# S5 input products in two joint groups of four row groups and four banks, with two smaller reorderings

## What was changed

The four S5 input drives of a step stand in two pairs: 0 and 1 behind half tile 5, 2 and 3 behind half tile 12 (before: 5, 7, 10 and 14). `DRIVE` gives each drive its two banks and the use of each: drives 0 and 2 take banks 2 and 3, drives 1 and 3 take banks 4 and 7. The turn of v, which also uses bank 7, stands behind half tile 10 instead of 11, and ScalarE copies it at 13 instead of 14, ahead of the gate of branch C. ScalarE's second copy of the probabilities is at 21 instead of 20. VectorE reads the fourth drive ahead of branch C's gate product. In layer 1's first step the low-part products of half tile 2 stand behind the high-part products of half tile 3.

```diff
+DRIVE = (((2, 0), (3, 0)), ((4, 1), (7, 0)), ((2, 1), (3, 1)), ((4, 2), (7, 2)))
...
-            full = [0, 0, SQ, SQ, 1, 9, 8, 1]
-            free = [6, 6, SQ, SQ, 2, 6, 5, 2]
+            full = [0, 0, 2, 2, 3, 9, 8, 3]
+            free = [6, 6, 2, 2, 4, 6, 5, 4]
...
                         if n == 13:
-                            gate("c_g", 0, 0)
-                        if n == 14:
-
-                            act.wait_ge(s.full[7].sem, s.full[7].at(s.full[7].per, ct))
+                            act.wait_ge(s.full[7].sem, s.full[7].at(2, ct))
                             act.wait_ge(s.pv_done.sem, s.pv_done.at(0, ct))
                             act.activation(work[:, 10, :], bank[7][:, :], ACT.Copy).then_inc(s.free[7].sem, 1)
+                            gate("c_g", 0, 0)
...
                         if n == 15:
-                            act.wait_ge(s.full[3].sem, s.full[3].at(SQ, ct))
+                            act.wait_ge(s.full[7].sem, s.full[7].at(3, ct))
                             gate("d_g", 1, 0)
-                        if n in (18, 20, 22):
-                            p_copy((n - 18) // 2)
+                        if n in (18, 21, 22):
+                            p_copy((18, 21, 22).index(n))
...
-                        for i in range(2):
-                            is_free(2 + i, q)
+                        for b, use in DRIVE[q]:
+                            is_free(b, use)
                         for i, u in enumerate((u_d, u_swap)):
                             row = 32 * ((q + 2 * i) % SQ)
-                            fill(2 + i, pe.matmul(bank[2 + i][:, :], s5_w[row:row + 32, i, :], u[row:row + 32, :],
-                                                  start=True, stop=True))
+                            b = DRIVE[q][i][0]
+                            fill(b, pe.matmul(bank[b][:, :], s5_w[row:row + 32, i, :], u[row:row + 32, :],
+                                              start=True, stop=True))
...
                     def s5_outputs():
                         pe.wait_ge(s.x_rot.sem, s.x_rot.at(SQ, ct))
+                        is_free(4, 3)
...
                         if g == 0:
-                            is_free(7, 1)
+                            is_free(7, 3)
...
                         unit_copied(pe, s, "v", ct)
-                        is_free(7, 0)
+                        is_free(7, 1)
...
-                    for q, at in enumerate((EARLY + 2 if first else 5, 7, 10, 14)):
+                    for q, at in enumerate((EARLY + 2 if first else 5, EARLY + 2 if first else 5, 12, 12)):
                         put(at, s5_drive, q)
...
-                    put(11, v_turn)
+                    put(10, v_turn)
...
-
-                        lo_ready(n, ct)
-                        for j in range(KH):
-                            ...
-                        mm.then_inc(s.mm_done.sem, 1)
+                        if begun and not first and n == 2:
+                            continue
+
+                        for m in (2, 3) if begun and not first and n == 3 else (n,):
+                            lo_ready(m, ct)
+                            for j in range(KH):
+                                k, w = m % 2 * KH + j, slice(P * j, P * (j + 1))
+                                mm = pe.matmul(o, w_lo[:, m % NHL, w], op_hi[k], start=False, stop=k == KT - 1)
+                                ...
+                            mm.then_inc(s.mm_done.sem, 1)
...
                 def s5_in(q):
-                    dve.wait_ge(s.full[2].sem, s.full[2].at(q + 1, ct))
-                    dve.wait_ge(s.full[3].sem, s.full[3].at(q + 1, ct))
-                    bu_re, bu_im = (bank[2 + i][:, :].rearrange("p (a b) -> p a b", a=4) for i in range(2))
+                    banks = [b for b, _ in DRIVE[q]]
+                    for b, use in DRIVE[q]:
+                        dve.wait_ge(s.full[b].sem, s.full[b].at(use + 1, ct))
+                    if q == 3:
+                        s.free[7].local += 1
+                    bu_re, bu_im = (bank[b][:, :].rearrange("p (a b) -> p a b", a=4) for b in banks)
...
                 s5_out(2)
+                s5_in(3)
                 own(silu2(0, "c_g", gx[:, 0, :]), s.own)
                 own(stt(y_out(2), xc, 0.25, gx[:, 0, :], MUL, MUL), s.gate_used[0])
-                s5_in(3)
                 s5_scan(3)
```

More of the change, by code:

```diff
@@ L1186, in step @@
                         mm.then_inc(s.hi_used.sem, 1)
-                        lo_ready(n, ct)
-                        for j in range(KH):
[L1190 to L1193, removed]
-                        mm.then_inc(s.mm_done.sem, 1)
+                        if begun and not first and n == 2:
[5 more added lines that the diff above has]
+                                mm = pe.matmul(o, w_lo[:, m % NHL, w], op_hi[k], start=False, stop=k == KT - 1)
+                                if j == 0:
+                                    mm.then_inc(s.raw_used.sem, 1)
+                            mm.then_inc(s.mm_done.sem, 1)
                         for part in between[n]:
@@ L1304, in dve_step @@
                 line.enter(ct, *counted)
-                for b, before in ((1, 5), (4, 1), (5, 1), (6, 1), (7, 1)):
+                for b, before in ((1, 5), (4, 1), (5, 1), (6, 1)):
                     s.free[b].local = before
@@ L1400, in s5_in @@
                     own(tt(w_re, w_re, t_, ADD), s.own)
-                    own(tt(w_im, bu_im, cos, MUL), s.free[3])
-                    own(tt(t_, bu_re, sin, MUL), s.free[2])
+                    own(tt(w_im, bu_im, cos, MUL), s.free[banks[1]])
+                    own(tt(t_, bu_re, sin, MUL), s.free[banks[0]])
                     own(tt(w_im, w_im, t_, SUB), s.own)
@@ L1439, in score_max @@
                         if t == ST - 1 and h == 1:
-                            dve.wait_ge(s.full[7].sem, s.full[7].at(1, ct))
+                            dve.wait_ge(s.full[7].sem, s.full[7].at(2, ct))
                         line(dve.memset(spare[:, :], 0.0), s.own)
```

## The program it belongs to

```python
def s5_branch(u, ...):                       # u (1, 512, 512): 32 groups of 16 channels
    ...
    bu_re = jnp.einsum('bsgc,gpc->bsgp', ug, bb_re)     # 64 complex states a group
    bu_im = jnp.einsum('bsgc,gpc->bsgp', ug, bb_im)
    _, _, x_re, x_im = lax.associative_scan(complex_combine, (a_re, a_im, bu_re, bu_im), axis=1)
    y = jnp.einsum('gcp,bsgp->bsgc', c_re, x_re) - jnp.einsum('gcp,bsgp->bsgc', c_im, x_im)
    ...

def reference(x, ...):                       # x (1, 512, 2048), float32
    for l in range(2):
        h = x * (1.0 + scale[:, None]) + shift[:, None]
        proj = h @ w_in[l]                   # 2048 x 6144
        ...                                  # branches A, B (attention), C (RG-LRU), D (S5)
        y = jnp.concatenate([y_a, y_b, y_c, y_d], axis=-1) @ w_out[l]
        x = layer_norm(ALPHA * x + (1.0 + gate[:, None]) * y, ln_g[l], ln_b[l])
    return x
```

## The kernel as it stood

| What | Value |
|---|---|
| median of 3 runs | 1738.55 us (1732.32 to 1742.79) |
| profiled execution, its own time | 1737.83 us |
| span of the profiled execution | 1736.0 us |
| mean granted TensorE clock | 0.986 of full speed |
| PE busy | 1675.8 us (97%) |
| DVE busy | 1163.6 us (67%) |
| ACT busy | 752.7 us (43%) |
| share of the chain that ended last: PE, DMA, DVE | 87%, 6%, 4% |

### Profiler output for the unedited kernel

How to read it: one execution, slowest core, us unless ns; L and a number is a source line. 1 busy time by engine, 2 the same in 40 slices (tenths; PEclk the granted TensorE clock), 3 DMA queues, 4 the chain that set the end, 5 groups by cost and what they waited for, 6 DMA issues and landing times.

```text
span 1736.0 us, 22888 instructions
## 1 busy us (share of the span) xinstructions
PE 1675.8 (97%) x7696; PEld 1271.2 (73%) x7696; DVE 1163.6 (67%) x2325; ACT 752.7 (43%) x988; POOL 179.7 (10%) x245
## 2 busy tenths in 40 slices
PE   5889999999999999999999999999999999999996
PEld 0346777778777777778887777777877777777885
DVE  1438975884796589558866783687378468733758
ACT  1326545454554555421127554644545464442112
POOL 2001111111111111000001111111111111100000
PEclk9899999999999999999999999999999999999998
DMA  9998899889989988967748887888988888875524
GB/s 365 341 315 217 201 234 250 220 202 246 231 216 231 235 217 190 222 259 263 235 158 200 195 200 179 201 201 188 219 190 201 195 202 194 185 191 210 194 97 116
DMA packets 317297, 373.58 MB, mean 215 GB/s; under 512 B 30584, under 2 KB 227536, under 8 KB 314512
## 3 DMA queue, kind: packets, MB, share of 16 engines
q1 hardware_dynamic: 288608, 270.57, 48.6%
q0 software_dynamic: 27936, 101.72, 32.8%
q10 hardware_dynamic: 656, 0.17, 0.0%
HBM read 263.89 MB, written 10.99 MB: 158 GB/s over the span
## 4 chain that ended last, share of the span: by engine, by line
PE 87%; DMA 6%; DVE 4%; ACT 1%; issue 1%; SPq 0%; ACTq 0%; DVEq 0%
PE bank L1226 19%; PE bank L1184 19%; PE bank L1191 18%; PE bank L1185 18%; DMA pro<-in_w_ada 4%; DMA w_lo<-raw 2%; PE bank L1066 2%; PE bank L1213 2%; PE bank L1098 1%; PE bank L1124 1%; DVE y_t L1561 1%; PE bank L914 1%; PE bank L1112 1%; PE bank L965 1%; PE bank L1074 1%
## 5 line engine op out<-in xcount | busy, mean ns | idle before, releaser
L1184 PE MATMUL bank<-op,w_hi 128*128 128x512 f32 x1456 | 583.0, 400 | 0.2 <-ACT w_hi L668 0.2
L1185 PE MATMUL bank<-op,w_hi 128*128 128x512 f32 x1456 | 568.8, 391 | 0.0
L1191 PE MATMUL bank<-op,w_lo 128*128 128x512 f32 x1456 | 362.4, 391 | 4.7 <-DMA w_lo<-raw 4.5
L668 ACT ACTIVATE w_hi<-raw 128x1024 fp32r<-128x1024 f32 x188 | 199.3, 1060 | 380.0 <-PE bank L1185 232.3
L1184 PEld LDWEIGHTS bank<-op,w_hi 128*128 128x128 f32 x1456 | 273.7, 188 | 90.0 <-issue 33.9
L1191 PEld LDWEIGHTS bank<-op,w_lo 128*128 128x128 f32 x1456 | 272.9, 188 | 65.5 <-DMA w_lo<-raw 9.1
L1185 PEld LDWEIGHTS bank<-op,w_hi 128*128 128x128 f32 x1456 | 273.8, 188 | 56.0 <-issue 1.7
L601 POOL DMA_DIRECT2D w_lo<-raw x190 | 165.6, 872 | 1350.8 <-ACT w_lo L671 1135.5
L671 ACT ACTIVATE w_lo<-raw 128x1024 fp32r<-128x1024 f32 x188 | 198.4, 1055 | 86.3 <-PE bank L1191 84.6
L1226 PE MATMUL bank<-w_hi,op 128*128 128x512 f32 x960 | 232.7, 393 | 2.1 <-ACT op L860 2.1
L1561 DVE SCALAR_TENSOR_TENSOR ada_acc<-ada_in,cond,ada_acc 128x512 f32<-128x512 f32 x225 | 169.1, 752 | 64.2 <-DMA ada_in<-in_w_ada 45.1
(11 more groups left out here) (228 smaller groups left out, 1524.7 us busy)
## 6 DMA issues: line engine op xcount, KB each, us to landing
raw<-in_w_in SPq DMA_DIRECT2D x192, 512.0 KB, 4.5
w_lo<-raw POOLq DMA_DIRECT2D x190, 512.0 KB, 5.2
ada_in<-in_w_ada SPq DMA_DIRECT2D x256, 256.0 KB, 4.7
pro<-in_w_ada SPq DMA_DIRECT2D x32, 1024.0 KB, 10.0
raw<-in_w_out SPq DMA_DIRECT2D x64, 512.0 KB, 4.7
y_t<-in_x SPq DMA_DIRECT2D x2, 2048.0 KB, 13.3
bias_t<-bias_rows_scratch SPq DMA_DIRECT2D x16, 256.0 KB, 7.7
y_t<-in_x SPq DMA_DIRECT2D x4, 1024.0 KB, 8.4
```

The lines of the kernel that those rows point to most:

```text
L668: act.activation(w_hi[:, n % NHL, :], raw[:, n % NRAW, :], ACT.Copy).then_inc(s.hi_done.sem, 1)
L1184: pe.matmul(o, w_hi[:, n % NHL, w], op_hi[k], start=k == 0, stop=False)
L1185: mm = pe.matmul(o, w_hi[:, n % NHL, w], op_lo[k], start=False, stop=False)
L1191: mm = pe.matmul(o, w_lo[:, n % NHL, w], op_hi[k], start=False, stop=k == KT - 1)
```

## Forecast, written ahead of the run

The prediction took TensorE to bound the kernel where the change acts (PE busy 97% of the span): about 1738.5 us, less 20 us for the drives, plus 1.5 us for a tighter step, gives 1720 us, range 1712 to 1733 us.

## Timing with the edit

Change in run time: -0.99%.

The changed kernel took 1721.04 us (median of 6 runs, 1719.38 to 1724.0) against 1737.89 us for the kernel before, run beside it: a ratio of 0.9901, with a 95% interval of 0.9884 to 0.9919. The profiled execution took 1719.88 us, with a span of 1718.1 us and a mean granted clock of 0.982.

The account below looks back on a forecast made before the run.

Parts of the forecast that it names:

- the side forecast: Whole kernel: faster by over 0.5%, chance 0.80; within 0.5% had 0.14 and slower 0.06.
- one saving, 20 us on TensorE: S5 input drives: two groups a step over eight steps, 16 times 1.25 us, make 20 us.
- a joint group: Two S5 input drives at one place, four row groups into four banks: about 1.3 us instead of 2.56 us.
- The inference from four column groups of the S5 outputs to four row groups: S5 outputs: two rounds of four column groups cost 2.12 us, 1.06 us each; four row groups might overlap likewise.
- The terms taken back: Steps of the kernel: 1 to 2 us taken back for a tighter step, 1.5 us in the sum.
- few new waits: PE at the drives and the turn of v: it waited for VectorE at a drive only once, 2.1 us.
- The new order in layer 1's first step: Acts once, on a wait of at most 2 us that may return at half tile 4; counted as nothing.
- ScalarE's copy: Later copy of the probabilities: frees ScalarE, which was said to be off the path; no gain counted.

## Review

### Why the prediction was right

The forecast was 1720 us with a range of 1712 to 1733 us; 1721.04 us was measured, on the side forecast. The sum rested on one saving, 20 us on TensorE, of which it took 1.5 us back.

- **The main cause: four row groups into four banks run side by side.** The forecast said that a joint group would cost about 1.3 us instead of 2.56 us. It costs 1.29 us in the trace (6.73 us between low-part groups less 5.44 us). With the drives apart again and everything else of the change kept, the kernel took 1735.09 us, 0.9966 of the time of the kernel before, against 0.9901 for the whole change. With joint places but only two row groups a group cost 2.15 us and the kernel took 1729.28 us. So two thirds of the 1.27 us that a group saves is the overlap of the row groups (0.86 us), and the rest is the second place in the stream (0.41 us). The inference from four column groups of the S5 outputs to four row groups was sound. That the four different banks are needed for it was not tested.
- **The terms taken back were mis-sized, and nearly cancelled.** The forecast expected few new waits, because PE had waited for VectorE at a drive only once, and took 1.5 us back. But a wait that is absent from the table can be absent by a little. In the kernel before, VectorE's last S5 turn (its last operation is the second row) ended shortly before PE came from a low-part group (first row) to the S5 outputs (last row) of a layer 0 step:

```profile
533.49 1.98 PE L1191 MATMUL bank<-op,w_lo 128*128 128x512 f32 x8
534.00 0.69 DVE L1553 TENSOR_TENSOR work<-work 128x512 f32<-128x512 f32 x1
...
535.40 0.62 PE L1074 MATMUL bank<-y_t,s_w 128*32 x1
```

The turn ended at 534.00 + 0.69 = 534.69 us, 0.71 us before the outputs started at 535.40. In layer 0's two other loop steps it was 0.74 and 0.35 us, in layer 1's four steps 1.8 to 2.3 us. In the changed kernel the same place reads:

```profile
530.09 1.97 PE L1197 MATMUL bank<-op,w_lo 128*128 128x512 f32 x8
...
532.77 0.69 DVE L1562 TENSOR_TENSOR work<-work 128x512 f32<-128x512 f32 x1
...
533.61 0.61 PE L1077 MATMUL bank<-y_t,s_w 128*32 x1 [1.55 <-DVE work L1562]
```

Here the outputs start 0.15 us after the turn's end (533.46 to 533.61), so of the 0.71, 0.74 and 0.35 us before some 0.2 to 0.6 us were slack, by this estimate. PE is there 1.55 us early and waits. VectorE hardly waits once it has the first scores of a step (from 478 to 534 us its waits make 1.3 us, none much over 0.2 us), and between them and the S5 outputs PE saves about one drive of 1.28 us, more than that slack. About as much is lost again in layer 0, where VectorE has twice the conditioning work of layer 1 (two accumulations a piece instead of one, 752 ns each). The waits make 4.6 us in three steps; the two steps that can be read alone keep 1.40 and 1.35 us of 2.54. With 1.04 us of VectorE's work left out ahead of this point, by making one product of branch C for 8 of 512 columns, the waits fell to 0.8 us in all and the loop steps of layer 0 from 150.7 to 149.7 us, while layer 1's stayed at 148.16 us, so VectorE's work is the cause. In layer 0's first step, where VectorE held PE for 2.1 us behind half tile 10 before and after, only 0.37 us were saved; that step isn't resolved further.
- **The new order in layer 1's first step was counted as nothing.** That the wait may come back at half tile 4 was right; that it costs nothing was not. The wait grew from 1.84 to 2.44 us, and the eight products behind it took 3.68 us instead of 1.98, 2.1 us in all in the profile. With this part undone the kernel took 1716.99 us (a ratio of 0.9869 against 0.9901), though the intervals overlap.
- **ScalarE's copy was called off the path.** In the profiles the copy was on the path once: in layer 1's first step the old place made the low part of half tile 21 late, where its transfer was also slow (8.3 us), and 4.2 us of the 6.76 us that this step saved are not the drives'. With the copy put back alone that step was 3.92 us longer again, while the timed runs (1723.03 us, ratio 0.9893) don't show a difference. So this gain is shown for the profiled executions only.

The sum: 20.3 us from the drives, less 4.6 us at the S5 outputs and 2.1 us from the order, plus 4.2 us from the copy, less 1.3 us of scatter ahead of the first drive, make 16.5 us; the spans differ by 17.9 us. The shortfall of layer 0's first step and small gains in other stretches make up the difference, and they weren't told apart. The timed medians fell by 16.85 us where 18.5 us were forecast. That this is so close is partly luck: 6.7 us went at the S5 outputs and by the order, where the forecast had taken back 1.5 us, and 4.2 us came back through the copy, which it had at nothing.

### What to carry to other kernels

Small products that use only 32 rows each were worth putting at one place, in different row groups (here also in different banks): four cost what two did, 1.29 and 1.28 us. Before counting such a saving, look in each kind of step at the next place where the shortened engine meets the second busiest one, and measure by how much that one comes early; no wait in the table doesn't mean much slack, and here 0.2 to 0.6 us of it hid a new wait of 1.5 us a step. A product put ahead of a late operand helps only if the operands behind it don't hang on the buffer that it now frees later.

### What the runs showed of the hardware

The granted clock fell behind a short wait. In the changed kernel, windows of PE (us, PE busy, clock, DMA share, GB/s) behind the wait at layer 1's half tile 4:

```profile
core 0: us, PE busy (x), PEclk, DMA share, GB/s
938.00:941.80 3.80, 3.80 (x18) 1.00 1.05 257
941.84:944.28 2.44, 0.00 (x0) 1.00 0.89 173
944.28:947.70 3.42, 3.42 (x8) 0.52 0.76 184
947.80:951.40 3.60, 3.60 (x17) 1.00 0.46 129
```

PE was busy, stood for 2.44 us, and then had 0.52 of its clock, near the lower of its two levels of 1.2 and 2.4 GHz, for the eight products behind the wait, which took 3.68 us instead of 1.98. With the low part of half tile 2 back in its place PE stood for 1.82 us in this stretch and the eight products behind it ran at full clock, in 2.11 us. So the wait of 2.44 us cost about 1.7 us more than itself. With the copy of the probabilities put back, a wait of 2.0 us in layer 1's first step was followed by eight products in 2.88 us, with a granted clock of 0.69. In the kernel before the wait at that place was 1.9 us, and the eight products took 3.35 us at 0.58; so a good part of what that stall cost came after the wait.
